# Feed-forward norm weights applied per partition at the transposed blocks

### What does this kernel compute?

```python
def rmsnorm(x, w):
    return x * rsqrt(mean(x * x, axis=-1) + 1e-6) * w

def swiglu(h, w_gate, w_up, w_down):
    return (silu(h @ w_gate) * (h @ w_up)) @ w_down

x = x + 0.5 * swiglu(rmsnorm(x, ffn1_norm), ffn1_w_gate, ffn1_w_up, ffn1_w_down)
x = x + sink_window_attention(rmsnorm(x, mix_norm), w_qkv, b_qkv, sinks, w_o, b_o)
x = x + 0.5 * swiglu(rmsnorm(x, ffn2_norm), ffn2_w_gate, ffn2_w_up, ffn2_w_down)
return rmsnorm(x, final_norm)
```

### Which lines change?

The feed-forward's norm now only scales by the root, and the norm weights are applied where the transposed blocks are split: features lie on partitions there, so a weight is one value per partition (`w_col`). A block v now holds one feature block k of four row tiles, in its own bank, where it held one row tile's four feature blocks. The first weights come in row halves with semaphores of their own, ahead of them no norm row. The first product's steps wait for one feature block at a time. ScalarE's kept copies are gone: GpSimd adds the split parts of blocks 0 to 7 instead. Later blocks are transposed at other places between the plain steps.

```diff
 def turn_bank(q, v):
-    return 2 + v % 2 if q and v < 8 else 4 + v % 4
+    if q and v < 8:
+        return 2 + v % 2
+    return v - 2 if v in (4, 5) else 4 + v % 2 if v in (6, 7) else 4 + v % 4
...
@@ sync
-            for t in (4, 5, 6):
+            for t in range(4, TT):
                 load_x(x, t)
-            load_norm(ffn1_norm, 0)
-            load_x(x, 7)
-            load_stage(0, 0)
+            for rows in range(2):
+                for m, weights in enumerate((ffn1_w_gate, ffn1_w_up)):
+                    sp.dma_start(stage[m][:, 4 * rows:4 * rows + 4, :],
+                                 weights[rows * HALF:(rows + 1) * HALF, 0:GROUP].rearrange("(k p) c -> p k c", p=P)
+                                 ).then_inc(gate_up_loaded if rows else first_weights[m], 16)
...
@@ gpsimd
+            def keep(q, v):
+
+                pool.wait_ge(form_ready, FORMS * q + v + 1)
+                pool.wait_ge(form_turned, TURNED * q + (4 if v < 4 else 8))
+                form, k = form_of(v)
+                pool.tensor_tensor(kept(q, form, k), forms[:, form, 0, k, :].bitcast(F32),
+                                   forms[:, form, 1, k, :].bitcast(F32), ALU.add).then_inc(form_kept, 1)
+
+            for v in range(8):
+                keep(0, v)
...
+            for v in range(8):
+                keep(1, v)
...
@@ tensor
             def turn_block(q, v):
-                form, j = form_of(v)
-                m = N_FFN[q] + (4 + j if form in (A21, A22) else j)
                 before = turned_before(q, v)
-                if before is not None and before < 8:
-                    pe.wait_ge(form_kept, 8 * q + before + 1)
-                elif before is not None:
+                if before is not None:
                     pe.wait_ge(form_ready, FORMS * q + before + 1)
...
-                pe.wait_ge(hn_done, m + 1)
+                pe.wait_ge(hn_done, N_FFN[q] + (4 if v < 8 else 8))
+                for j in range(4):
+                    mm = turn_one(q, v, j)
                 mm.then_inc(form_turned, 1)
...
+            def turn_first():
+
+                for j in range(4):
+                    pe.wait_ge(hn_done, N_FFN1 + j + 1)
+                    for v in range(6):
+                        mm = turn_one(0, v, j)
+                        if j == 3:
+                            mm.then_inc(form_turned, 1)
...
             def plain_step(q, p, m):
...
+                for kt in range(4):
+                    if streamed:
+                        pe.wait_ge(form_ready, 4 * p + kt + 1)
...
             def first_groups(q):
                 plain_step(q, 0, 0)
+                if not q:
+                    blocks(q, 6, 8)
                 plain_step(q, 0, 1)
                 plain_step(q, 1, 0)
+                if q:
+                    blocks(q, 8, 12)
                 plain_step(q, 1, 1)
-                blocks(q, 8, 10)
                 plain_step(q, 2, 0)
-                blocks(q, 10, 12)
+                if q:
+                    blocks(q, 12, 16)
+                else:
+                    blocks(q, 8, 12)
                 plain_step(q, 2, 1)
-                blocks(q, 12, 14)
                 plain_step(q, 3, 0)
-                blocks(q, 14, 16)
+                if not q:
+                    blocks(q, 12, 16)
                 plain_step(q, 3, 1)
...
@@ scalar
-            def keep(q, v):
-
-                act.wait_ge(form_turned, TURNED * q + v + 1)
-                act.activation(kept(q, *form_of(v)), banks[turn_bank(q, v)][:, :], ACT.Copy).then_inc(form_kept, 1)
...
+                act.activation(forms[:, FORM_AT[form], 0, k, :], src, ACT.Copy,
+                               scale=w_col[:, q, 0, wc:wc + 1] if v < TURNED else 1.0).then_inc(form_hi, 1)
...
@@ vector
+                dve.wait_ge(rstd_done, m + 1)
+                dve.tensor_scalar(h_of(q, m), x_res[:, tile_of(m), :], stat[:, RSTD, m % 4:m % 4 + 1], None, ALU.mult
+                                  ).then_inc(hn_done, 1)
...
+                    dve.scalar_tensor_tensor(out=lo, in0=banks[turn_bank(q, v)][:, :], scalar=w_col[:, q, 0, wc:wc + 1],
+                                             in1=hi.bitcast(F32), op0=ALU.mult, op1=ALU.subtract).then_inc(form_ready, 1)
...
```

More of the change, by code:

```diff
@@ L141, in turn_bank, with weight_of @@
 def turn_bank(q, v):
-    return 2 + v % 2 if q and v < 8 else 4 + v % 4
+    if q and v < 8:
+        return 2 + v % 2
+    return v - 2 if v in (4, 5) else 4 + v % 2 if v in (6, 7) else 4 + v % 4
 def turned_before(q, v):
-    if q and v < 8:
-        return v - 2 if v >= 2 else None
-    return v - 4 if v >= (12 if q else 4) else None
+    if v >= 12:
+        return v - 4
+    if q:
+        return v - 2 if 2 <= v < 8 else None
+    return {6: 0, 7: 1, 8: 6, 9: 7, 10: 2, 11: 3}.get(v)
+def weight_of(v):
+    form, k = form_of(v)
+    return k if form in (A11, A21) else 4 + k
 def trunk(nc, x, ffn1_norm, ffn1_w_gate, ffn1_w_up, ffn1_w_down, mix_norm, ffn2_norm,
@@ L189, in trunk @@
     s2_raw = at("s2_raw", 184, [P, 4, HALF])
+    s3_raw = at("s3_raw", 88, [P, 4, HALF])
     FORM_AT = [A11, A12, S2, S3, S1, A22, S4, S4]
@@ L219, in trunk @@
     neg_sink = at("neg_sink", 214, [P, 2, 2, 4], skip=96)
+    w_col = at("w_col", 214, [P, 2, 2, KD], skip=256)
+    w_row = at("w_row", 188, [KD, P])
     BUF_OF = {A11: 1, A12: 6, S2: 2, S3: 4, S1: 0, A22: 5, S4: 3}
@@ L239, in trunk @@
         norm_w_loaded = sem("norm_w_loaded")
+        first_weights = [sem(f"first_weights{m}") for m in range(2)]
+        w_row_loaded = sem("w_row_loaded")
+        w_turned = sem("w_turned")
+        w_ready = sem("w_ready")
         bias_loaded = sem("bias_loaded")
@@ L340, in form_raw @@
                 return s2_raw[:, j, :]
-            return kept(q, A12, j) if form == S4 else hn[:, j, 0:HALF] if form == S3 else hn[:, j, HALF:D]
+            return kept(q, A12, j) if form == S4 else s3_raw[:, j, :] if form == S3 else hn[:, j, HALF:D]
         def form_summed_at(q, form, j):
@@ L504, in _ @@
                 sp.dma_start(k_bias[:, :], bk).then_inc(bias_loaded, 16)
+                sp.dma_start(w_col[:, 1, 0, :], ffn2_norm.rearrange("(k p) -> p k", p=P)).then_inc(bias_loaded, 16)
             sp.dma_start(v_bias[:, :], bv.broadcast_to([P, KV_DIM])).then_inc(bias_loaded, 16)
-            load_norm(mix_norm, N_MIX)
+            load_norm(mix_norm, 0)
             feed_forward(0, x)
@@ L541, in _ @@
                 load_qkv(n)
-            load_norm(ffn2_norm, N_FFN2)
             for m in range(2, 12):
@@ L553, in _ @@
                 spill_x(t)
-            load_norm(final_norm, N_FINAL)
+            load_norm(final_norm, N_FFN2)
             feed_forward(1, x_mid)
@@ L610, in columns, with turn_one @@
                         for k in ks]
+            def turn_one(q, v, j):
+                form, k = form_of(v)
+                m = N_FFN[q] + (4 + j if form in (A21, A22) else j)
+                half = 0 if form in (A11, A21) else HALF
+                return pe.transpose(banks[turn_bank(q, v)][:, j * P:(j + 1) * P],
+                                    h_of(q, m)[:, half + k * P:half + (k + 1) * P], ident[:, :])
             def turn_block(q, v):
-                form, j = form_of(v)
-                m = N_FFN[q] + (4 + j if form in (A21, A22) else j)
                 before = turned_before(q, v)
-                if before is not None and before < 8:
-                    pe.wait_ge(form_kept, 8 * q + before + 1)
-                elif before is not None:
+                if before is not None:
                     pe.wait_ge(form_ready, FORMS * q + before + 1)
+                if before is not None and before >= 8:
                     pe.wait_ge(form_summed, form_summed_at(q, S2, (before - 8) // 2))
@@ L625, in turn_block, with turn_first_weights @@
                     pe.wait_ge(ring_free, RING + R_O + 2 * O_UNITS)
-                if v == 0 and not q:
-                    pe.wait_ge(ident_ready, 2)
-                pe.wait_ge(hn_done, m + 1)
[L629 to L632, removed]
-                mm.then_inc(form_turned, 1)
+                pe.wait_ge(hn_done, N_FFN[q] + (4 if v < 8 else 8))
+                for j in range(4):
+                    mm = turn_one(q, v, j)
+                mm.then_inc(form_turned, 1)
+            def turn_first_weights():
+                pe.wait_ge(ident_ready, 2)
+                pe.wait_ge(w_row_loaded, 16)
+                pe.transpose(banks[0][:, 0:KD], w_row[:, :], ident[0:KD, 0:KD]).then_inc(w_turned, 1)
+            def turn_first():
[5 more added lines that the diff above has]
+                            mm.then_inc(form_turned, 1)
             def plain_step(q, p, m):
                 form, b = PLAIN[p]
+                streamed = not q and m == 0 and p < 2
                 pe.wait_ge(slot_ready, slots_before(q, 1) - 8 + 2 * b + m + 1)
-                pe.wait_ge(form_ready, FORMS * q + [4, 8, 8, 8, 16, 16, 16, 16][p])
+                if not streamed:
```

(166 more changed lines are left out.)

### What did one profiled run look like?

One profiled execution on the slowest core, in us unless ns is written; L12 is line 12 of the kernel. 1 busy time (PEld: TensorE's weight loads), 2 busy tenths in 40 slices (PEclk: granted clock), 3 DMA queues, 4 the chain that ended last, 5 costly groups with the idle time before them and its releaser, 6 DMA issues.

```text
span 1594.2 us, 21762 instructions
## 1 busy us (share of the span) xinstructions
PE 1573.1 (99%) x7432; PEld 1310.2 (82%) x7432; DVE 1054.3 (66%) x1811; ACT 688.0 (43%) x1422; POOL 58.9 (4%) x52
## 2 busy tenths in 40 slices
PE   6999999999999999999999999999999999999998
PEld 5888888888888888888888888888888888888886
DVE  7965556565468755953678777766555555497666
ACT  7433333333244444633566655433333333344454
POOL 0000000000000000050222100000000000000000
PEclk9999999999999999999999999999999999999999
DMA  5343222222485333443222422332333332874343
GB/s 175 112 138 120 99 99 99 99 99 99 152 329 186 112 95 97 126 102 83 53 55 66 161 91 80 112 119 99 99 111 115 114 111 73 299 244 137 94 133 119
DMA packets 157735, 195.59 MB, mean 123 GB/s; under 512 B 43617, under 2 KB 96993, under 8 KB 157665
## 3 DMA queue, kind: packets, MB, share of 16 engines
q1 hardware_dynamic: 157520, 194.42, 37.8%
q10 hardware_dynamic: 144, 0.26, 0.0%
HBM read 145.89 MB, written 48.76 MB: 122 GB/s over the span
## 4 chain that ended last, share of the span: by engine, by line
PE 95%; DVE 2%; DMA 1%; ACT 1%; issue 1%; SPq 0%; DVEq 0%; ACTq 0%
PE bank L601 92%; PE bank L822 1%; PE bank L836 1%; DMA stage_u<-in_ffn_w_up 1%; PE bank L631 1%; PE bank L750 0%; DVE hn L1390 0%; DVE raw L1506 0%; DMA a_raw<-hidden_forms 0%; ACT forms L939 0%; DVE slot L1454 0%; DVE forms L1427 0%; ACT x_res L945 0%; ACT slot L966 0%; DVE w L1362 0%
## 5 line engine op out<-in xcount | busy, mean ns | idle before, releaser
L601 PE MATMUL bank<-forms,slot 128*128 128x512 f32 x3744 | 852.1, 389 | 0.7 <-DVE forms L1427 0.3
L601 PEld LDWEIGHTS bank<-forms,slot 128*128 128x128 f32 x3744 | 701.8, 188 | 147.4 <-issue 1.4
L601 PE MATMUL bank<-b_ring,a_ring 128*128 128x512 f32 x1848 | 420.6, 389 | 0.1
L601 PEld LDWEIGHTS bank<-b_ring,a_ring 128*128 128x128 f32 x1848 | 346.5, 188 | 72.3 <-DVE b_ring L1558 0.5
L1002 ACT ACTIVATE buf<-bank 128x512 f32<-128x512 f32 x120 | 71.5, 598 | 333.9 <-PE bank L601 332.7
L1523 DVE TENSOR_TENSOR buf<-buf,bank 128x512 f32<-128x512 f32 x120 | 82.1, 686 | 181.9 <-PE bank L601 94.3
L1020 ACT ACTIVATE a_ring<-a_raw 128x512 fp32r<-128x512 f32 x154 | 97.0, 630 | 211.0 <-DMA a_raw<-hidden_forms 211.0
L1555 DVE TENSOR_TENSOR a_ring<-a_raw,a_ring 128x512 fp32r<-128x512 f32 x154 | 106.2, 689 | 108.8 <-ACT a_ring L1020 108.7
L601 PE MATMUL bank<-w,hT 128*128 128x512 f32 (+1 forms) x576 | 116.9, 358 | 0.6 <-DVE w L1362 0.6
L601 PE MATMUL bank<-hT,w 128*128 128x512 f32 x480 | 114.3, 394 | 0.0
L601 PEld LDWEIGHTS bank<-w,hT 128*128 128x128 f32 x576 | 93.6, 189 | 15.8 <-DVE w L1362 0.8
(11 more groups left out here) (126 smaller groups left out, 1177.8 us busy)
## 6 DMA issues: line engine op xcount, KB each, us to landing
a_raw<-hidden_forms SPq DMA_DIRECT2D x154, 256.0 KB, 2.7
hidden_forms<-buf SPq DMA_DIRECT2D x148, 256.0 KB, 2.1
stage_g<-in_ffn_w_gate SPq DMA_DIRECT2D x22, 1024.0 KB, 5.5
stage_u<-in_ffn_w_up SPq DMA_DIRECT2D x22, 1024.0 KB, 7.9
down_w<-in_ffn_w_down SPq DMA_DIRECT2D x16, 1024.0 KB, 9.0
x_res<-in_x SPq DMA_DIRECT2D x16, 512.0 KB, 8.2
stage_qkv<-in_attn_w_qkv SPq DMA_DIRECT2D x32, 256.0 KB, 3.7
stage_o<-in_attn_w_o SPq DMA_DIRECT2D x64, 128.0 KB, 2.9
```

Of the source, the lines that this page charges most:

```text
L601: mm = pe.matmul(psum, lhs, rhs, start=(first and n == 0 and v == 0), stop=(last and n == len(parts) - 1 and v == 2), skip_group_check=True)
```

### How fast was the old version?

| | before |
|---|---|
| median of 3 runs | 1596.16 us (1596.11 to 1596.66) |
| span of the profiled execution | 1594.2 us |
| TensorE matmul busy | 1573.1 us (99%) |
| VectorE busy | 1054.3 us (66%) |
| ScalarE busy | 688.0 us (43%) |
| GpSimd busy | 58.9 us (4%) |
| TensorE share of the chain that ended last | 95% |
| TensorE's longest wait (transposes, for the normed x_res) | 10.8 us |

### What happened to the run time?

Change in run time: +0.17%.

The changed kernel takes 1599.36 us (median of 17 runs, 1597.13 to 1600.52) against 1596.18 us before (1595.97 to 1596.72). The ratio is 1.0017, with a 95% interval from 1.0011 to 1.0024: slower by 0.2%. The profiled execution took 1597.73 us, with a span of 1595.9 us, 1.7 us over the span of before. It is one of the shorter runs of a spread that the kernel before does not have; the mean granted TensorE clock is 0.999 in the runs up to 1597.7 us and 0.997 or 0.998 in those from 1598.9 us on.

What follows compares the result with a forecast made beforehand. TensorE was taken to bound the kernel, 1573.1 of 1594.2 us busy. The terms 6.3 - 3.2 - 1.5 gave about 1.6 us gained, 1594.5 us, range 1590.5 to 1599.5.

Steps and rivals of the forecast that it cites:

- The start: First feed-forward's start: gate matmuls begin near 14 instead of 19.56, 5.5 us gained; a 0.8 us wait may go too.
- the wait near 42.4 us: After the start of the first feed-forward: a 0.8 us wait at 42.4 that may go as well.
- GpSimd's sums: Both feed-forward prologues: eight sums of about 1.4 us overlap the weights' low parts and slow VectorE, 1.5 us charged.
- the way to 1600 us: Both prologues: GpSimd stretches VectorE's work by several microseconds each, TensorE waits, time 1600 us; chance of slower 0.24.
- The stretch before the second feed-forward: Before the second feed-forward, VectorE's order unchanged: about 1.5 us lost for norms and 1.7 us for a bank.
- the norms: Before the second feed-forward: a feature block needs all four row tiles' norms, so transposes wait, about 1.5 us lost.
- the bank: Before the second feed-forward: block 6 waits for a low part queued behind the output addition, another 1.7 us lost.
- the first term: First feed-forward's start: matmuls 5.5 us earlier and a 0.8 us wait gone, 6.3 us gained.

### Why was the prediction wrong?

The forecast was 1594.5 us, 1.6 us faster; measured were 1599.36 us, 3.2 us slower. That this lies just inside the range's upper end, 1599.5 us, is luck: the time moved the other way.

The main cause of the slowdown is a new TensorE wait before the second feed-forward. The change frees a transposed block's bank only when VectorE has written its low part, where ScalarE's early copy had freed it. VectorE's order was left as it was, with the low part of block 4 behind two w_o parts (low parts of the attention's output weights) and an output addition, so TensorE waits 2.2 us for block 6's bank. Moving the low parts of blocks 4 and 5 ahead of those operations, and nothing else, removed the wait and took the kernel from 1598.16 to 1595.10 us in the same group of runs, level with the 1596.02 us before the change (the ratio's interval, 0.9986 to 1.0004, holds 1).

Point by point:

- **The start (forecast: 5.5 us earlier and a 0.8 us wait gone).** The mechanism was right, its size too large: the term was 6.3 us in all. The first gate matmuls came 4.6 us earlier (14.94 against 19.56), and the wait near 42.4 us went. Left out of the sum was that two blocks are transposed behind the new start instead of before it, 0.8 us of TensorE's time. From the first gate matmul to the third SiLU the kernel before took 34.88 us, the changed kernel 37.14 us, and the changed kernel with GpSimd's sums delayed 35.86 us (14.64 to 50.50). So without the sums 3.6 us of the earlier start are left, not 6.3. This is the term that was mis-sized most.
- **GpSimd's sums (forecast: 1.5 us for both feed-forwards together).** Right in mechanism, too small in size. At the start alone they cost 1.3 us of that stretch (37.1 to 37.2 us in the five profiles with the sums there, 35.9 in the two without), and with these eight sums moved behind six of VectorE's eight weight parts the kernel took 1596.47 us, 1.7 us less; before the second feed-forward they add 0.8 us to a wait (next point). VectorE's weight parts, which read two SBUF operands, took up to 1.72 us beside the sums instead of 0.68 us; its low parts of blocks, with one operand in PSUM, kept their pace. The Trainium skill, page "SBUF — State Buffer", section "Who interferes with whom", says that a VectorE instruction with two SBUF inputs contends with a GpSimd instruction that reads SBUF, and calls the shared ports an exclusive lock. The trace agrees: 1.72 us is 0.68 and 1.04 more, less than one GpSimd sum of 1.30 us (median of 16), and single sums were stretched too, up to 2.29 us. The forecast had also named GpSimd as the way to 1600 us, by several microseconds at each feed-forward; that the time came near this is luck, for these are 1.3 and 0.8 us.
- **The stretch before the second feed-forward (forecast: 1.5 us for the norms and 1.7 us for the bank).** Both waits were named, and at both places. The first was 0.8 us in the profiled run, since scaling by the root alone takes 0.75 us a tile where the norm with weights took 1.28 us. The second was 2.2 us: the 1.7 us counted VectorE's order alone, but GpSimd also works here and stretches the two w_o parts from 2.35 to 3.87 us. With those sums delayed, the wait was 1.4 us. All told TensorE fell from 2.3 us ahead to 1.3 us behind, 3.6 us where 3.2 us was forecast. The first wait is a new dependence on a transfer: VectorE takes w_o parts ahead of the last two norms, and TensorE now needs all four norms at once. In the seven saved profiles of the changed kernel and its variants this wait is 0.7 to 1.7 us, the longest where ScalarE could begin on the w_o parts only at 917.07 us instead of 915.80; the kernel before has none there.
- **What the sum lacked.** A wait that long can also cost TensorE its clock. In a run with the wait made 4.1 us long the granted clock fell to its lower level behind it, which cost 1.4 us beyond the wait. The changed kernel's longer runs show a lower mean clock (0.997 or 0.998 against 0.999). Where it falls in them was not seen: every saved profile of the changed kernel has the full clock. That the 2.2 us wait does it is not shown; moving the low parts ahead narrowed the spread only from 2.5 to 2.1 us.

In the profiled run 3.6 us gained at the start, less 1.3 us for GpSimd there, less 3.6 us before the second feed-forward, leave 1.3 us lost. The spans differ by 1.7 us; the rest lies behind, where the changed kernel has one more new wait, 0.7 us for VectorE's low part of a down weight:

```profile
1565.64 23.45 PE L634 MATMUL bank<-b_ring,a_ring 128*128 128x512 f32 x102 [0.67 <-DVE b_ring L1635]
```

The longer runs take the median further, to 3.2 us in the 17 runs; their cause stays open. The forecast failed in the first term: it took the start's earlier matmul for gain almost in full, 6.3 us where 3.6 us was left, and with 2.7 us less of it the balance changed sign.

### What carries over to other kernels?

A change that hands a buffer's release to another engine moves that release into the other engine's order: read there what stands ahead of it. Here a bank's release that stood behind three other operations cost about 3 us; moving it ahead of them brought the kernel level with the one before, and with GpSimd's first sums delayed as well it was faster than before (1593.67 us beside 1596.02, the ratio's interval from 0.9980 to 0.9998). When work goes to GpSimd because it is idle, look for VectorE operations with two SBUF operands in the same stretch, and start the GpSimd work where VectorE has slack. An earlier first matmul counts only up to the work that has slipped behind it and the next wait.

### What did the runs show of the hardware?

- Scaling 128x1024 float32 values by one value per partition took VectorE 0.75 us, where the same with a second tensor operand took 1.28 us. The Trainium skill, page "VectorE: DVE Perf Modes", section "The perf-mode tier table (the rule you actually need)", gives `tensor_scalar` on float32 in SBUF a twofold rate; in the trace the one operation took 1.7 times as long as the other.
- TensorE's clock fell from 2.4 to 1.2 GHz behind a single wait of 4.1 us in work that was dense before and after. The Trainium skill, page "TensorE: Matmul & The Clock Gate", section "HAM oscillation — how this bites in real kernels", tells of waits for data between bursts of matmuls that do this; the trace agrees for this wait. In the profiles with waits of 1.4 and 2.2 us at the same place the clock stayed full, and so it did through the 4.2 us wait at the changed kernel's start, which has one small matmul ahead of it.
- The kernel before varies by 0.8 us in 17 runs, and the variant with both the low parts moved ahead and GpSimd's first sums delayed (1593.67 us, the fastest of all) by 3.6 us in 11, although TensorE's longest wait behind 40 us in its profiled run is 0.7 us. Nor does the mean clock sort the runs of the variants: with the low parts moved ahead alone, the shortest run, 1594.39 us, has 0.998. About 1 us of such spread can come from the wait for the normed rows, 0.7 to 1.7 us in the saved profiles; what makes the rest of the longer runs stays open.
